# Embedding norm's rows in two channel halves, and a new order of the first products

**Profile.** One profiled execution on the slowest core, in us unless ns is written; L12 is line 12 of the kernel. 1 busy time (PEld: TensorE's weight loads), 2 busy tenths in 40 slices (PEclk: granted clock), 3 DMA queues, 4 the chain that ended last, 5 costly groups with the idle time before them and its releaser, 6 DMA issues.

```text
span 350.9 us, 4384 instructions; the slowest of 8 cores (342.4 to 350.9 us)
## 1 busy us (share of the span) xinstructions
PE 318.9 (91%) x1649; PEld 256.7 (73%) x1649; DVE 272.5 (78%) x366; ACT 209.3 (60%) x279; POOL 29.9 (9%) x44
## 2 busy tenths in 40 slices
PE   4298799997997999999999998897999999999991
PEld 4186556985975877878878886676688888888881
DVE  1577959998987486878553878998997798679785
ACT  1257394776362517763553898770777679668640
POOL 1002002950000000100000002001000000000001
PEclk9678999998999999999999999999989898989997
DMA  7997750337053300003699999887599999999931
GB/s 166 278 340 250 256 182 0 111 108 293 0 181 116 129 1 0 2 0 121 181 335 316 309 317 309 276 276 259 147 314 321 333 332 340 337 328 311 356 115 60
DMA packets 22628, 73.75 MB, mean 210 GB/s; under 512 B 4048, under 2 KB 4432, under 8 KB 22480
## 3 DMA queue, kind: packets, MB, share of 16 engines
q1 hardware_dynamic: 22608, 73.48, 63.6%
HBM read 72.39 MB, written 1.05 MB: 209 GB/s over the span
## 4 chain that ended last, share of the span: by engine, by line
PE 65%; DVE 13%; ACT 6%; DMA 5%; issue 4%; SPq 3%; POOL 2%; POOLq 0%; DVEq 0%; ACTq 0%
PE ps L454 62%; DMA w_raw<-in_weights 5%; DVE w_lo L1086 4%; ACT w_hi L819 3%; SPq L378 2%; PE ps L540 2%; PE ps L534 1%; DVE xb L1099 1%; DVE stats L1092 1%; DVE hT_lo L1123 1%; DVE stats L1450 1%; POOL orms L1545 1%; POOL rstd L1545 1%; ACT gates L1010 0%; POOL rstd L1544 0%
## 5 line engine op out<-in xcount | busy, mean ns | idle before, releaser
L1086 DVE TENSOR_TENSOR w_lo<-w_raw,w_hi 128x1024 fp32r<-128x1024 f32 x118 | 138.1, 1224 | 8.5 <-ACT w_hi L819 8.4
L819 ACT ACTIVATE w_hi<-w_raw 128x1024 fp32r<-128x1024 f32 x118 | 116.5, 1050 | 24.4 <-DMA w_raw<-in_weights 24.1
L454 PE MATMUL ps<-w_hi,hT_hi 128*128 128x512 f32 (+2 forms) x280 | 113.7, 406 | 10.0 <-DVE w_lo L1086 3.6
L454 PE MATMUL ps<-w_lo,hT_hi 128*128 128x512 f32 (+2 forms) x280 | 110.6, 395 | 0.0
L454 PE MATMUL ps<-w_hi,hT_lo 128*128 128x512 f32 (+2 forms) x280 | 110.6, 395 | 0.0
L454 PEld LDWEIGHTS ps<-w_hi,hT_hi 128*128 128x128 f32 (+1 forms) x280 | 53.2, 190 | 26.8 <-issue 9.5
L454 PEld LDWEIGHTS ps<-w_hi,hT_lo 128*128 128x128 f32 (+1 forms) x280 | 53.1, 190 | 12.8
L454 PEld LDWEIGHTS ps<-w_lo,hT_hi 128*128 128x128 f32 (+1 forms) x280 | 53.3, 190 | 11.2
L454 PE MATMUL ps<-w_hi,uT_hi 128*128 128x512 f32 (+1 forms) x68 | 27.2, 399 | 0.0
L454 PE MATMUL ps<-w_hi,uT_lo 128*128 128x512 f32 (+1 forms) x68 | 26.5, 390 | 0.0
L454 PE MATMUL ps<-w_lo,uT_hi 128*128 128x512 f32 (+1 forms) x68 | 26.5, 390 | 0.0
(11 more groups left out here) (215 smaller groups left out, 391.6 us busy)
## 6 DMA issues: line engine op xcount, KB each, us to landing
w_raw<-in_weights SPq DMA_DIRECT2D x118, 512.0 KB, 6.6
xb<-in_x_prior SPq DMA_DIRECT2D x7, 512.0 KB, 5.6
gates<-in_b_gate SPq DMA_DIRECT2D x1, 1024.0 KB, 5.1
lng<-in_ln_g SPq DMA_DIRECT2D x2, 512.0 KB, 8.8
lnb<-in_ln_b SPq DMA_DIRECT2D x2, 512.0 KB, 9.8
xb<-in_x_own SPq DMA_DIRECT2D x2, 256.0 KB, 3.4
lng<-in_ln_emb_g SPq DMA_DIRECT2D x1, 512.0 KB, 7.0
lnb<-in_ln_emb_b SPq DMA_DIRECT2D x1, 512.0 KB, 10.7
```

Source lines behind the costliest of these rows:

```text
L454: return nc.tensor.matmul(o, lhsT, rhs, start=start, stop=stop, skip_group_check=True)
L819: return fn(dst, src, ACT.Copy)
L1086: V.tensor_tensor(w_lo[:, s, :], w_raw[:, s, :], w_hi[:, s, :].bitcast(F32), ALU.subtract).then_inc(dve_wlo, 1)
```

**Old kernel.**

- time, median of 2 runs: 353.12 us (352.23 to 354.01)
- the profiled execution's own time: 352.91 us
- its span (core 2, the slowest; the cores' spans are 342.4 to 350.9 us): 350.9 us
- PE (TensorE matmul) busy: 318.9 us, 91%
- DVE (VectorE) busy: 272.5 us, 78%
- ACT (ScalarE) busy: 209.3 us, 60%
- POOL (GpSimd) busy: 29.9 us, 9%
- moved by DMA: 73.75 MB, mean 210 GB/s
- chain that ended last, largest shares: PE 65%, DVE 13%, ACT 6%, DMA 5%

**Reference program.**

```python
h = layer_norm(concat([meta, x], 1), ln_emb_g, ln_emb_b)
proj = h @ w_in                       # 1024 -> q, f, i, g (512 each), attention q/k/v, gates
a_q, a_f, a_i, a_g, b_q, b_k, b_v, g_a, g_b = split(proj)
lower_bounds = cumsum(softmax(lb_logits, axis=0), axis=0)
f = lb + (1 - lb) * sigmoid(a_f); k = 1 - f; v = a_i; q = silu(a_q)
out_a = gated_linear_recurrence(q, k, v, log(f))      # chunks of 64
out_b = sliding_window_attention(rope(b_q), rope(b_k), b_v, sink)
merged = sigmoid(g_a + ..) * (out_a @ w_proj_a) + sigmoid(g_b + ..) * (out_b @ w_proj_b)
h = layer_norm(ALPHA * h + merged @ w_o)
h = layer_norm(ALPHA * h + square(relu(h @ w_up)) @ w_down)
```

**Change tried.** The embedding norm's scale and shift rows come from the host already repeated for 128 partitions and cut into two channel halves (each 0.5 MB, scale and shift together), in place of two broadcast loads of 0.5 MB. The first half is loaded right behind the own tile, the second behind the first weight granule; the normalisation waits for each half by itself. The table of the lower bounds is laid out per channel on the host. Tile 1 is loaded behind 4 granules (before: 6) and tile 2 behind 8 (before: 12). The product ext f moves ahead of q, the transposes of tile 1 into own i, those of tile 2 into q, and those of the own f and q results behind the first granule of ext f and ext i. ScalarE, VectorE and the splits are reordered to match. The amount of arithmetic stays as it was.

```diff
--- before.py
+++ after.py
@@ -68,7 +68,7 @@
         return ids
 
     shared["f"], shared["i"] = block("w_in", C_F), block("w_in", C_I)
-    UNITS.extend([("own_f", shared["f"]), ("own_i", shared["i"]), ("q", block("w_in", C_Q)), ("ext_f", shared["f"]),
+    UNITS.extend([("own_f", shared["f"]), ("own_i", shared["i"]), ("ext_f", shared["f"]), ("q", block("w_in", C_Q)),
                   ("ext_i", shared["i"]), ("f0", shared["f"])])
     kv = block("w_in", C_BK, n=256)
     UNITS.extend([("own_kv", kv), ("ext_kv", kv), ("i0", shared["i"]), ("bq", block("w_in", C_BQ)),
@@ -132,8 +132,8 @@
 LAST_UNIT = {g: n for n, (_, ids) in enumerate(UNITS) for g in ids}
 
 
-def build(nc, x_own, x_ext, x_prior, ln_emb_g, ln_emb_b, weights, b_gate, lb_logits, a_norm_g, sink, ln1_g, ln1_b,
-          ln2_g, ln2_b, c_ident, c_tri, c_mask, c_rope, c_valid, out):
+def build(nc, x_own, x_ext, x_prior, weights, b_gate, lb_logits, a_norm_g, sink, ln1_g, ln1_b,
+          ln2_g, ln2_b, c_ident, c_tri, c_mask, c_rope, c_valid, t_norm, t_bounds, out):
     b_gate, a_norm_g, sink = b_gate[0], a_norm_g[0], sink[0]
     h_d = nc.dram_tensor("h_scratch", [P, D], F32, kind="Internal").ap()
 
@@ -165,8 +165,8 @@
     xb = sb("xb", [P, 3, D])
     res = sb("res", [P, D], at=at_x + 8 * D)
     y = sb("y", [P, D], at=at_x)
-    lng = sb("lng", [P, D])
-    lnb = sb("lnb", [P, D])
+    ln_rows = sb("ln_rows", [P, 2, D])
+    lng, lnb = ln_rows[:, 0, :], ln_rows[:, 1, :]
     lbrow = sb("lbrow", [P, HALF])
     omlrow = sb("omlrow", [P, HALF])
 
@@ -280,8 +280,8 @@
 
     x_half_in = sem("x_own_half_in")
     x_in = [sem(f"x_in{i}") for i in range(3)]
-    lng_in, lnb_in, ident_in, small_in, const_in, lbrow_in = (sem(n) for n in (
-        "ln_emb_g_in", "ln_emb_b_in", "ident_in", "small_in", "const_in", "lbrow_in"))
+    ident_in, small_in, const_in, lbrow_in = (sem(n) for n in ("ident_in", "small_in", "const_in", "lbrow_in"))
+    rows_in = [sem(f"ln_emb_rows_in{half}") for half in range(2)]
     w_landed = [sem(f"w_landed{i}") for i in range(SLOTS)]
     h_saved, h_in, bgate_in, normg_in, vmb_in, ln1_in, ln2_in, out_saved = (sem(n) for n in (
         "h_saved", "h_in", "bgate_in", "normg_in", "vmb_in", "ln1_in", "ln2_in", "out_saved"))
@@ -377,18 +377,23 @@
                 granule_done(sp, before)
             sp.dma_start(w_raw[:, slot_of(g), :], weights[g]).then_inc(w_landed[slot_of(g)], 16)
 
+        def norm_rows(half):
+            sp.dma_start(ln_rows[:, :, HALF * half:HALF * (half + 1)], t_norm[half]).then_inc(rows_in[half], 16)
+
         x_tile(0)
+        norm_rows(0)
         sp.dma_start(ident[:, :], c_ident).then_inc(ident_in, 16)
-        sp.dma_start(lng[:, :], ln_emb_g.partition_broadcast(P)).then_inc(lng_in, 16)
-        sp.dma_start(lnb[:, :], ln_emb_b.partition_broadcast(P)).then_inc(lnb_in, 16)
-        for g in range(6):
+        granule(0)
+        norm_rows(1)
+        for g in range(1, 4):
             granule(g)
         x_tile(1)
-        for g in range(6, 12):
+        for g in range(4, 8):
             granule(g)
         x_tile(2)
-        with nc.allow_non_contiguous_dma(reason="small per-channel tables"):
-            sp.dma_start(lbl[:, :, :], lb_logits.rearrange("a (h p) -> p a h", p=P)).then_inc(small_in, 16)
+        for g in range(8, 12):
+            granule(g)
+        sp.dma_start(lbl[:, :, :], t_bounds).then_inc(small_in, 16)
         sp.dma_start(sinks[:, :], sink.partition_broadcast(P)).then_inc(small_in, 16)
         sp.dma_start(lbrow[:, :], lb_logits[0].partition_broadcast(P)).then_inc(lbrow_in, 16)
         sp.dma_start(omlrow[:, :], lb_logits[1].partition_broadcast(P)).then_inc(lbrow_in, 16)
@@ -576,19 +581,22 @@
         last_banks = [ps[:, 0, 0:HALF // 2], ps[:, 1, 0:HALF // 2]]
 
 
+        def transpose_own_f():
+            act_took(pe, "own_f")
+            transpose4(6, lambda h: fpre[:, P * h:P * (h + 1)], pe_fT)
+
+        def transpose_q():
+            act_took(pe, "q")
+            transpose4(7, lambda h: qpre[:, P * h:P * (h + 1)], pe_qT)
+
         pe.wait_ge(ident_in, 16)
         warm(WARM_UP)
         transpose_tokens(0)
         tokens("own_f", 0)
-        tokens("own_i", 0)
-        act_took(pe, "own_f")
-        transpose4(6, lambda h: fpre[:, P * h:P * (h + 1)], pe_fT)
-        tokens("q", 0, after={1: lambda: transpose_tokens(1)})
-        tokens("ext_f", 1, META)
-        transpose_tokens(2)
-        act_took(pe, "q")
-        transpose4(7, lambda h: qpre[:, P * h:P * (h + 1)], pe_qT)
-        tokens("ext_i", 1, META)
+        tokens("own_i", 0, after={2: lambda: transpose_tokens(1)})
+        tokens("ext_f", 1, META, after={0: transpose_own_f})
+        tokens("q", 0, after={1: lambda: transpose_tokens(2)})
+        tokens("ext_i", 1, META, after={0: transpose_q})
         tokens("f0", 2)
         decay_sums(0)
         tokens("own_kv", 0, n=256)
@@ -879,29 +887,31 @@
 
         w_high(1)
         hT_high(0)
-        w_high(8)
+        w_high(5)
         taken("own_f", fpre[:, :])
-        w_high(10)
+        w_high(7)
+        hT_high(1)
+        w_high(9)
         taken("own_i", pv[:, :])
+        w_high(11)
+        forget(0)
         w_high(12)
-        hT_high(1)
-        taken("q", qpre[:, :])
-        w_high(14)
 
         act.wait_ge(dve_lbd, 1)
         fn(lb[:, :], lbd[:, :], ACT.Sigmoid)
         fn(oml[:, :], lbd[:, :], ACT.Sigmoid, scale=-1.0)
-        fn(lbrow[:, :], sg[:, :], ACT.Sigmoid)
-        fn(omlrow[:, :], sg[:, :], ACT.Sigmoid, scale=-1.0).then_inc(act_lb, 1)
+        fn(lbrow[:, :], fl[:, :], ACT.Sigmoid)
+        fn(omlrow[:, :], fl[:, :], ACT.Sigmoid, scale=-1.0).then_inc(act_lb, 1)
         act.wait_ge(pe_fT, 1)
         fn(fst[:, :, :].rearrange("p h n -> p (h n)"), ps[:, 6, :], ACT.Sigmoid).then_inc(act_fs, 1)
 
-        act.wait_ge(act_lb, 1)
-        forget(0)
         hT_high(2)
+        taken("q", qpre[:, :])
         act.wait_ge(pe_qT, 1)
         fn(qsig[:, :], ps[:, 7, :], ACT.Sigmoid).then_inc(act_qs, 1)
         log_tables()
+        w_high(14)
+        values(0)
         w_high(16)
         act.wait_ge(dve_of, 1)
         fn(fst[:, :, :], fst[:, :, :], ACT.Ln).then_inc(act_oln, 1)
@@ -910,7 +920,6 @@
         act.wait_ge(dve_scan, 1)
         fn(QE[:, :], pin[:, 2, :], ACT.Exp)
         fn(decay[:, :], heads4(pin[:, 2, :])[:, :, CHUNK - 1], ACT.Exp).then_inc(act_Eq, 1)
-        values(0)
         decays(0)
         forget(1)
 
@@ -1185,34 +1194,34 @@
             link(V.bn_stats(stats[:, 0, half, :], xb[:, 0, HALF * half:HALF * (half + 1)]))
         V.bn_aggr(mv[:, 0, :], stats[:, 0, 0:2, :].rearrange("p a b -> p (a b)")).then_inc(dve_stats, 1)
         dve.wait_ge(dve_stats, 1)
-        dve.wait_ge(lng_in, 16)
         for half in range(2):
             hs = slice(HALF * half, HALF * (half + 1))
+            dve.wait_ge(rows_in[half], 16)
             link(V.scalar_tensor_tensor(xb[:, 0, hs], xb[:, 0, hs], mv[:, 0, 0:1], lng[:, hs], ALU.subtract, ALU.mult))
             if half == 0:
                 dve.wait_ge(pool_rstd, 1)
-                dve.wait_ge(lnb_in, 16)
             V.scalar_tensor_tensor(xb[:, 0, hs], xb[:, 0, hs], rstd[:, 0:1], lnb[:, hs], ALU.mult, ALU.add
                                    ).then_inc((dve_h0, dve_h)[half], 1)
         w_low(1)
         hT_low(0)
-        w_low(6)
+        w_low(4)
         stats_x(1)
+        w_low(5)
+        norm_x(1)
+        w_low(7)
+        hT_low(1)
         w_low(9)
-        norm_x(1)
+        stats_x(2)
+        w_low(10)
+        norm_x(2)
         w_low(12)
-        stats_x(2)
-        hT_low(1)
-        norm_x(2)
 
         dve.wait_ge(small_in, 32)
         dve.wait_ge(lbrow_in, 32)
         V.tensor_tensor(lbd[:, :], lbl[:, 0, :], lbl[:, 1, :], ALU.subtract)
         mark(V.tensor_scalar(negsink[:, :], sinks[:, :], -1.0, None, ALU.mult))
-        V.tensor_tensor(sg[:, :], lbrow[:, :], omlrow[:, :], ALU.subtract).then_inc(dve_lbd, 1)
-        w_low(13)
+        V.tensor_tensor(fl[:, :], lbrow[:, :], omlrow[:, :], ALU.subtract).then_inc(dve_lbd, 1)
         hT_low(2)
-        w_low(14)
         dve.wait_ge(act_lb, 1)
         link(V.tensor_scalar(noml[:, :], oml[:, :], -1.0, None, ALU.mult))
         mark(V.memset(scanmask[:, :], 1.0))
@@ -1237,10 +1246,11 @@
                              ALU.add).then_inc(dve_scan, 1)
         dve.wait_ge(act_qs, 1)
         V.tensor_tensor(pin[:, 0, :], ps[:, 7, :], qsig[:, :], ALU.mult).then_inc(dve_q, 1)
+        w_low(14)
         stats_x(3)
-        w_low(16)
         decayed_keys(0)
         forget(1)
+        w_low(16)
         norm_x(3)
         log_low(1)
         w_low(17)
@@ -1636,6 +1646,9 @@
     arrays["weights"] = np.stack([
         big[w][P * k:P * (k + kn), c:c + n].reshape(kn, P, n).transpose(1, 0, 2).reshape(P, kn * n)
         for w, k, kn, c, n in BLOCKS])
+    arrays["t_bounds"] = np.ascontiguousarray(arrays["lb_logits"].reshape(2, HEADS, P).transpose(2, 0, 1))
```

(2 more changed lines are left out.)

**After the run.** New time over old: 1.0343, so slower.

| | before | after |
|---|---|---|
| time, median | 352.77 us (10 runs) | 364.68 us (11 runs) |
| ratio to the kernel before | | 1.0343, 95% interval 1.030 to 1.0386 |
| the profiled execution's own time | 352.91 us | 365.23 us |
| its spans by core | 342.4 to 350.9 us | 358.6 to 363.2 us |

The change made the kernel slower by 3.4%, about 12 us. Timed again beside other kernels on another chip, where the kernel before took 352.47 us, the changed kernel stood at 1.0311 (1.0273 to 1.0348).

The account below looks back on a forecast made before the run. TensorE, busy 91% of the span, was taken to bound the kernel almost everywhere but at the start. Gains of 4.2 + 1 + 2 + 1 less 0.7 lost made 7.5 us: 345.5 us predicted, 341.5 to 350.5 us.

Parts of the forecast that it names:

- The start: Before TensorE's first product: half-size rows read without a broadcast bring it from 17.54 to 13.3 us, 4.2 us gained.
- The cold clock: At TensorE's start: the shorter idle should leave less time at a cold clock, 1 us gained.
- Waits for weights: TensorE after the start, stopped 3.3 us by weights: ext f reuses loaded weights while q's arrive, removing 2 us.
- The decay chain: Before the level products: the chain starts earlier, but VectorE is nearly full there, so 1 us gained.
- the wait of 2.2 us in front of the level products: TensorE's 2.2 us wait before the level products was said to hang on the decay chain.
- The other side: q's late use delays key and value weights, holds ScalarE's queue, pushes level products back: near 356 us; slower by over 2%, 0.03.
- That later stages keep what the start gives: After the start: later stages are paced by TensorE and should keep the gain; no separate size given.

**Why the prediction was wrong.**

The prediction was 345.5 us, 341.5 to 350.5 us, with 3% for slower by over 2%. Measured: 364.68 us against 352.77 us. The main cause is the new order of work on ScalarE and VectorE: it puts weight splits, and the work on tile 1, in front of steps that a later product of TensorE hangs on. That product, the forget gates' weights with tile 3 (f1), waits for the low part of tile 3, which VectorE makes only after the scan of the own tile's forget gates and the multiplications behind it. That low part came 12.3 us later (medians of the cores: 78.1 us before, 90.3 us after), and the kernel ended 12 us later. Of the 12.3 us, 4.5 had gathered by the low part of tile 2, 4.9 between it and the scan, and 2.9 behind the scan. With two moves in these two programs (the logarithms of the forget gates ahead of four splits, and the split of own i's last granule ahead of tile 1's parts) the changed kernel went from 1.0311 to 1.0069 of the kernel before, timed on one chip; its loads, and the order of TensorE's products, stayed as changed.

- **The start, 4.2 us gained forecast, none measured.** This term was read from one core, the slowest. There the first scaling waited for the broadcast shift row till 13.37 us. But before the change the first product began between 13.98 and 18.87 us, depending on the core, and the median was 15.65 us; after, it was 15.85 us. On the core that was read, it began at 16.10 us, not at 13.3. The first half was indeed scaled earlier, at 8.61 us. But the second half's rows, forecast for near 10 us, came for 12.73 us, and behind them VectorE had two passes, a split and a low part to do without a gap. With the rows in halves alone, all else as before, the kernel ran at 0.998 of the kernel before (0.9953 to 1.0012).
- **The cold clock, 1 us gained forecast.** On core 2 the granted clock from 15 to 20 us rose from 0.50 (the 1.2 GHz level) to 0.71 on average, so the direction held. From 25 to 30 us, where TensorE stood waiting for own i's granules and was busy 2.46 us in place of 4.52, it was 0.74 in place of 0.88. The clock is not the main cause of the loss. On the first chip the changed kernel's cores had lower mean clocks (0.924 to 0.954 against 0.942 to 0.984 in the traces), but on another chip they had 0.963 to 0.991 and those of the kernel before, timed beside it, 0.962 to 0.996, and the ratio was still 1.0311.
- **Waits for weights, 2 us fewer forecast, 5.5 us more measured** (3.3 to 8.8 us on core 2, which before had waited longest of the eight; the others had 0.7 to 2.9 us, so most had no 2 us to lose). The forecast looked at which granules the products need and when the queues bring them. It did not put ScalarE's and VectorE's programs beside it. Tile 1's transposes inside own i put tile 1's normalisation and its high and low part in front of the splits of own i's last granules. TensorE stood 2.66 us and 3.50 us. With own i's last granule split ahead of tile 1's parts the 3.50 us were gone, and the low part of tile 3 came 3.8 us earlier.
- **The decay chain, 1 us gained forecast: the step that failed most.** This chain, from the forget gates over their clamp, logarithm and scan to the level products, was said to start earlier. Its input, the clamped forget gates, came 3.4 us later instead (55.3 against 51.9 us, medians of the cores), and then the logarithm began 7.6 us behind the clamp (0.5 before), since ScalarE had four splits, a copy and the waits for granules 14 and 15 in front of it. With the two logarithms put ahead of those, the lag was 0.5 us again, the scan came at 58.7 us in place of 63.6, and the ratio was 1.0213 (1.0156 to 1.027) in place of 1.0343, on another chip. Behind the scan two low parts had been moved, on a VectorE that is busy 23.73 of the 23.90 us between scan and tile 3's low part; that stretch grew by 2.9 us, and when the same two were moved there in the kernel before, with the rows in halves, by 2.75 us. The prediction also put the wait of 2.2 us in front of the level products. The rows show it in front of f1's product, ended by tile 3's low part.
- **The other side was named, and held for too small.** The prediction said that late key and value weights could hold ScalarE's in-order queue and push the level products back, and put the time then near 356 us; to anything slower by over 2% it gave 3%. The place was right: ScalarE's queue did hold the logarithm. But late granules alone were not the reason: with q put back ahead of ext f they arrived in time, and the logarithm still began 7.8 us behind the clamp (ratio 1.0268). The diff showed the moved lines; reading ScalarE's program from the q sigmoid to the logarithm would have shown four splits of 1.05 us, two of them new there, and a copy that waits for a product.
- **That later stages keep what the start gives** was not tested as it was meant, since the start gave nothing. They kept the delay: 12.3 us late at tile 3's low part, 12 us late at the end.

In the trace of after, a split of ScalarE waits 3.19 us for its granule while the logarithm behind it, whose input is ready, waits too. The Trainium skill states the rule ("TensorE: Matmul & The Clock Gate", Architectural detail): "ACT/DVE are strict FIFO", while TensorE may pull a weight load ahead. For ScalarE this trace agrees.

Left open: why tile 2's low part is still 1.9 us later than before with both moves (48.1 against 46.2 us). The 2.7 us that TensorE still waits for a granule of own i behind tile 1's normalisation is a candidate; it was not tried. Nor is it sure that the change made them: on the same chip that low part came at 47.8 us in the kernel before with the rows in halves and only the two low parts moved. In the kernel with both moves tile 3's low part is 4.4 us later than before and the time 2.4 us longer (0.0069 of 352.47 us); with the rows in halves and only those two low parts moved it is 3.4 us later and the time is 1.0018 of before (0.9979 to 1.0057). So a delay of a few us at this low part seems not to reach the end one for one (the kernel before was not traced on that chip), and why is open too.

**What to carry to other kernels.**

When a reordering is costed, write the programs of all engines side by side around it, and ask of every instruction that moved what is now behind it: an in-order engine that waits for weights holds back every short step behind them, however ready that step is (here the logarithm, 7.6 us). Find the product that waits next, follow it back to the step it hangs on, and keep work that can wait out of that stretch. And read a term from all cores before it is added up: the slowest core's wait at one place need not be the others'.

**What the runs showed of the hardware that was not expected.**

- The same broadcast load took quite different times on different cores. Before the change the shift row landed 6.6 us after its issue on core 1 and 10.7 us on core 2, and the scaling of the first half began anywhere from 9.3 to 13.4 us. With rows laid out per partition it began between 8.2 and 10.9 us.
- VectorE's instructions took longer while GpSimd worked. The first normalising pass of a tile (L1099) took 1.28 us with GpSimd idle and 1.75 us while it formed the differences; a level multiplication took 1.26 us in place of 0.41. Timeline of VectorE, before, core 2:

```profile
67.67 1.75 DVE L1099 SCALAR_TENSOR_TENSOR xb<-xb,mv,lng 128x1024 f32<-128x1024 f32 x1
...
74.23 1.26 DVE L1257 TENSOR_TENSOR X<-X,pin 128x256 f32<-128x256 f32 x1
75.42 0.41 DVE L1256 TENSOR_TENSOR X<-X,pin 128x256 f32<-128x256 f32 x1
```

GpSimd's last difference ends at 75.2 us, and the rows behind it are short. The Trainium skill ("SBUF — State Buffer", SBUF: two separate sides) describes a port pair that the two share, held for a whole instruction by whichever comes first, for VectorE instructions with two inputs in SBUF against a GpSimd one that reads SBUF. These rows agree with that; GpSimd's own differences took from 0.61 to 1.59 us for one size. It makes a split moved into this stretch dearer too: 1.63 us at 71.92 us against 1.21 us later.
